# Finer waits in the expert mixtures, unread matmuls in TensorE's gaps, and first loads by quarters

### What does this kernel compute?

```python
for i in range(2):
    mix = retention_mixer(x, ...) if i == 0 else swa_mixer(x, ...)
    x = layer_norm(ALPHA * x + mix, ...)
    ffn = hier_moe(x, ...)            # 4 groups x 4 experts, top-1 group, top-2 experts in it
    x = layer_norm(ALPHA * x + ffn, ...)

# retention_mixer: q, k, v, g = split(x @ w_in); 4 heads; rope; decayed scores; group norm;
#                  (silu(g) * o) @ w_out
# hier_moe, per expert: h = t @ w_in; a, u = split(h)
#                       out += (silu(a) * u * combine) @ w_out
```

### Which lines change?

1. Opening. Before, the sync queue loads the first weight piece, x in two halves, the rest of the first unit, the positions and constants, then the other units. Now x comes in four quarters from ScalarE's queue and the first piece in two halves from the sync queue; the second unit is issued once the third quarter of x is in, the positions after it, most constants two units later. The splits go by the same parts. VectorE computes the rotary angles after the splits of pieces 2 and 3 rather than before the split of piece 2, and the constants at piece 9. The later small loads (decay, parameters, x by rows, 2 MB) move from ScalarE's queue to GpSimd's.
2. Unread matmuls (`keep_busy`): 128x128 bf16 times 256 columns into a PSUM bank that is written anew before it is read. 24 at the start, 32 and 18 around the rank products in each mixture, 52 before attention.
3. Finer waits: `project_vg` waits per bank; the first pairs wait for the gathered tiles that they read; `gathered(r, 2)` moves behind half a product.
4. Order: `project_back` finishes one PSUM bank, signals, then does the other; `transpose_act` goes ahead of `transpose_onehot`, and at the end between the halves of a scatter.
5. Several per-layer semaphores become one each, counted over both layers.

```diff
-            sp.dma_start(ring_low[:, 0, 0:PIECE], d["w_ret_in"][0][:, 0:PIECE]).then_inc(first_piece_in, 16)
             for half in range(2):
-                ks = slice(half * KT // 2, (half + 1) * KT // 2)
-                sp.dma_start(x_staged[:, ks, :], d["x_cols"][:, ks, :]).then_inc(xT_in[half], 16)
+                cols = slice(half * PIECE // 2, (half + 1) * PIECE // 2)
+                sp.dma_start(ring_low[:, 0, cols], d["w_ret_in"][0][:, cols]).then_inc(first_piece_in[half], 16)
 ...
+                if u == 1:
+                    sp.wait_ge(xT_in[2], 16)
 ...
                 for i in range(4):
                     w = piece(HEAD_PIECES * h + 4 * j + i, 2)
                     for t in range(TT):
+                        if i == 0:
+                            bank_free(t)
 ...
+            def keep_busy(bank, n):
+                for _ in range(n):
+                    mm(ps[:, bank, 0:2 * P], ones, tri_ones[:, :], start=True, stop=True)
 ...
                 pe.wait_ge(tri_ready, 1)
-                pe.wait_ge(m["chosen_ready"], 1)
+                keep_busy(3, 32)
+                pe.wait_ge(chosen_ready, L + 1)
 ...
+                keep_busy(3, 18)
                 rounds = load_rounds(pe, L)
 ...
-                    for f in range(FT):
-                        for n in range(2):
+                    for n in range(2):
+                        for f in range(FT):
                             for e in range(2):
 ...
-                    last.then_inc(m["y_done"], 1)
+                        last.then_inc(m["y_done"], 1)
 ...
                         if i == 0:
-                            gathered(r, 0)
+                            evacuated(r, KT // 2 - 2)
+                            evacuated(r, KT // 2 - 1)
                         elif i == 1:
                             gathered(r, 1)
                         elif i == PAIRS // 2 - 1:
-                            gathered(r, 2)
+                            evacuated(r, max(q for q in range(3 * KT) if 5 + q % 3 == 4 + i % 2))
                         hidden(i, 0, r)
+                        if i == PAIRS // 2 - 1:
+                            gathered(r, 2)
                         if i == 0:
                             pe.wait_ge(m["onehot_ready"], 2 * r + 2)
                             gather(r, 1)
+                            gathered(r, 0)
                         else:
+                            transpose_act(i - 1, base)
                             if i == 1:
                                 transpose_onehot(r, 1)
-                            transpose_act(i - 1, base)
 ...
-                    scatter(PAIRS - 2, base)
+                    scatter_half(PAIRS - 2, 0, base)
                     transpose_act(PAIRS - 1, base)
+                    scatter_half(PAIRS - 2, 1, base)
                     project_back(PAIRS - 1, base, r)
                     scatter(PAIRS - 1, base)
 ...
+                keep_busy(7, 52)
                 for t in range(TT):
                     for half in range(2):
                         transpose_x(t, half)
 ...
+            pe.wait_ge(pool_const, 2)
+            for _ in range(KEEP_BUSY):
+                last = mm(ps[:, 7, 0:2 * P], ones, tri_ones[:, :], start=True, stop=True)
+            last.then_inc(busy_done, 1)
             for h in range(HR):
```

More of the change, by code:

```diff
@@ L65 @@
 EVACUATIONS = len(GATHERS) * KT // 2
+X_QUARTERS = 4
+K_QUARTER = KT // X_QUARTERS
+KEEP_BUSY = 24
 RET_UNITS = 2 * (3 * HR + HR)
@@ L252, in build @@
         trig_in = sem("trig_in")
-        xT_in = [sem("xT_in0"), sem("xT_in1")]
-        first_piece_in = sem("first_piece_in")
+        consts_in = sem("consts_in")
+        busy_done = sem("busy_done")
+        first_high = sem("first_high")
+        first_low = sem("first_low")
+        xT_in = [sem(f"xT_in{i}") for i in range(X_QUARTERS)]
+        first_piece_in = [sem("first_piece_in0"), sem("first_piece_in1")]
         x_in = sem("x_in")
@@ L302, in build @@
         pool_const = sem("pool_const")
+        logits_ps = sem("logits_ps")
+        chosen_ready = sem("chosen_ready")
+        rank_ps = sem("rank_ps")
+        rounds_ready = sem("rounds_ready")
+        combine_ready = sem("combine_ready")
+        xn_ready = sem("xn_ready")
+        x_high = sem("x_high")
+        x_low = sem("x_low")
         exp_arg = sem("exp_arg")
@@ L387, in moe_unit_used @@
                 pair, kind = MOE_ORDER[n]
-                used = "h_half" if kind < 2 else "h_done" if kind < 4 else "y_done"
-                sp.wait_ge(M[L][used], r * PAIRS + pair + 1)
+                if kind < 4:
+                    sp.wait_ge(M[L]["h_half" if kind < 2 else "h_done"], r * PAIRS + pair + 1)
+                else:
+                    sp.wait_ge(M[L]["y_done"], 2 * (r * PAIRS + pair + 1))
             def mixture(L, slot_used):
@@ L489, in project_qk @@
                     for half in range(2):
-                        w = piece(HEAD_PIECES * h + 2 * j + half, KT)
+                        if h == 0 and j == 0 and half == 0:
+                            pe.wait_ge(first_low, 1)
+                            w = piece_of(0, KT)
+                        else:
+                            w = piece(HEAD_PIECES * h + 2 * j + half, KT)
                         for k in range(KT):
-                            if h == 0 and j == 0 and half == 0 and k % (KT // 2) == 0:
-                                pe.wait_ge(x_split_low, 1 + 2 * k // KT)
+                            if h == 0 and j == 0 and half == 0 and k % K_QUARTER == 0:
+                                pe.wait_ge(x_split_low, 1 + k // K_QUARTER)
+                                if k == KT // 2:
+                                    pe.wait_ge(w_low, 1)
                             for n, (a, b) in enumerate(SPLIT_PRODUCTS):
@@ L500, in project_vg, with bank_free @@
             def project_vg(h, j):
[L502 to L508, removed]
+                def bank_free(t):
+                    if j == 1 and t == 0:
+                        if h > 0:
+                            pe.wait_ge(vg_done, 4 * h)
+                    elif j == 1:
+                        pe.wait_ge(rope_read, 2 * h + 1)
+                    elif t == 0:
+                        pe.wait_ge(rope_read, 2 * h + 2)
+                    else:
+                        pe.wait_ge(vg_done, 4 * h + 1)
                 for i in range(4):
@@ L637, in mixture @@
                                   w_router[:, L, k, :], start=(k == 0), stop=(k == KT - 1))
[L638 removed]
+                    last.then_inc(logits_ps, 1)
                 pe.wait_ge(tri_ready, 1)
[L641 removed]
+                keep_busy(3, 32)
+                pe.wait_ge(chosen_ready, L + 1)
                 mm(ps[:, 2, 0:NE], tri, chosen[:, 0, :], start=True, stop=True)
@@ L689, in project_back, with scatter_half @@
                                           start=(f == 0), stop=(f == FT - 1))
-                    last.then_inc(m["y_done"], 1)
+                        last.then_inc(m["y_done"], 1)
+                def scatter_half(i, n, base):
+                    pe.wait_ge(m["y_low"], 2 * (base + i) + n + 1)
+                    for t in range(TT):
+                        for part in range(2):
+                            last = mm(ps[:, 2 * t + n, :], onehotT[:, i, t * P:(t + 1) * P],
+                                      y_parts[:, part, n * BANK:(n + 1) * BANK],
+                                      start=(i == 0 and part == 0),
+                                      stop=(i == PAIRS - 1 and part == 1))
+                        if i == PAIRS - 1:
+                            last.then_inc(m["sums_done"], 1)
+                    if n == 1 and i < PAIRS - 1:
+                        last.then_inc(m["scattered"], 1)
                 def scatter(i, base):
                     for n in range(2):
[L695 to L705, removed]
+                        scatter_half(i, n, base)
                 def transpose_onehot(r, half):
@@ L745, in gathered @@
                 def gathered(r, part):
-                    for name in ("gather_act", "gather_dve"):
-                        pe.wait_ge(m[name], r * EVACUATIONS + (part + 1) * KT // 2)
+                    evacuated(r, (part + 1) * KT - 2)
+                    evacuated(r, (part + 1) * KT - 1)
                 with pe.Fori(0, rounds) as r:
@@ L1038, in yT_high_part, with split_x_high, split_first_high @@
                         .then_inc(yT_high, 1)
-            for half in range(2):
-                ks = slice(half * KT // 2, (half + 1) * KT // 2)
-                act.wait_ge(xT_in[half], 16)
+            def split_x_high(i):
+                ks = slice(i * K_QUARTER, (i + 1) * K_QUARTER)
+                act.wait_ge(xT_in[i], 16)
                 af(xT_parts[:, 0, ks, :], x_staged[:, ks, :], ACT.Copy).then_inc(x_split_high, 1)
-                split_high(half)
+            def split_first_high(half):
+                cols = slice(half * PIECE // 2, (half + 1) * PIECE // 2)
```

(76 more changed lines are left out.)

100 lines of the change are left out of this document (46 added, 54 removed).

### What did one profiled run look like?

The page is one execution under the profiler, slowest core; times in us unless marked ns, Lnnn a source line. Parts: engine busy times, 40 slices in busy tenths (PEclk is TensorE's granted clock), DMA queues, the critical chain, the costliest instruction groups (busy, mean ns, idle before and its releaser), DMA issues.

```text
span 587.0 us, 7060 instructions
## 1 busy us (share of the span) xinstructions
PE 528.3 (90%) x2715; PEld 353.8 (60%) x2715; DVE 289.6 (49%) x503; ACT 190.4 (32%) x318; POOL 42.4 (7%) x47
## 2 busy tenths in 40 slices
PE   3889999999999995999999984998995999999980
PEld 3879879789777884545334433876784545334330
DVE  4845767648637676222221129699677222221127
ACT  4535344354435443212111121377542213111110
POOL 0000000000000000070000052000000070000001
PEclk9999999999999996999999997999996999999996
DMA  8998444645435572599999999970430699999901
GB/s 299 416 418 313 154 143 150 209 143 157 170 108 212 157 312 79 215 410 423 374 424 423 419 407 226 346 271 9 145 135 0 237 411 425 372 424 422 420 12 71
DMA packets 22929, 153.51 MB, mean 262 GB/s; under 512 B 3120, under 2 KB 3568, under 8 KB 4848
## 3 DMA queue, kind: packets, MB, share of 16 engines
q1 hardware_dynamic: 21232, 146.14, 66.1%
q0 software_dynamic: 576, 4.19, 1.7%
q10 hardware_dynamic: 1088, 2.72, 1.3%
HBM read 152.00 MB, written 1.05 MB: 261 GB/s over the span
## 4 chain that ended last, share of the span: by engine, by line
PE 83%; DVE 10%; issue 4%; ACT 2%; DMA 1%; POOL 0%; POOLq 0%; DVEq 0%; SPq 0%; ACTq 0%
PE ps L664 19%; PE ps L514 15%; PE ps L686 10%; PE ps L495 7%; PE ps L728 6%; PE ps L698 5%; PE ps L811 5%; PE ps L580 4%; PE ps L591 3%; PE ps L895 2%; DMA z<-in_x_cols 1%; PE ps L674 1%; DVE z L1608 1%; DVE moe_parts L1487 1%; DVE ret_parts L1244 1%
## 5 line engine op out<-in xcount | busy, mean ns | idle before, releaser
L1244 DVE TENSOR_TENSOR ret_parts<-ring_low,ret_parts 128x1024 fp32r<-128x1024 f32 x64 | 78.1, 1224 | 71.3 <-ACT ret_parts L1011 71.2
L664 PE MATMUL ps<-ring_low,moe_work 128*64 128x512 f32 x400 | 100.2, 594 | 3.8 <-issue 1.9
L1011 ACT ACTIVATE ret_parts<-ring_low 128x1024 fp32r<-128x1024 f32 x64 | 67.9, 1062 | 103.1 <-PE ps L514 60.9
L514 PE MATMUL ps<-ret_parts 128*128 128x512 f32 x384 | 90.0, 393 | 1.7 <-issue 1.7
L514 PEld LDWEIGHTS ps<-ret_parts 128*128 128x128 f32 x384 | 71.7, 188 | 17.9 <-issue 3.1
L664 PEld LDWEIGHTS ps<-ring_low,moe_work 128*64 128x64 f32 x400 | 32.0, 137 | 57.0 <-issue 53.8
L1580 DVE TENSOR_TENSOR moe_parts<-ps,moe_parts 128x512 fp32r<-128x512 f32 x32 | 20.6, 686 | 86.7 <-ACT moe_parts L1132 86.7
L1132 ACT ACTIVATE moe_parts<-ps 128x512 fp32r<-128x512 f32 x32 | 17.4, 595 | 137.3 <-PE ps L686 137.3
L495 PE MATMUL ps<-ret_parts 128*128 128x256 f32 x384 | 48.7, 289 | 11.8 <-DVE ret_parts L1244 11.8
L495 PEld LDWEIGHTS ps<-ret_parts 128*128 128x128 f32 x384 | 47.9, 198 | 12.1 <-DVE ret_parts L1244 12.0
L686 PE MATMUL ps<-ring_low,moe_work 128*64 128x512 f32 x176 | 43.8, 598 | 1.8 <-DVE moe_work L1572 1.8
(11 more groups left out here) (193 smaller groups left out, 576.0 us busy)
## 6 DMA issues: line engine op xcount, KB each, us to landing
ring_low<-in_w_moe_in SPq DMA_DIRECT2D x50, 1024.0 KB, 9.0
ring_low<-in_w_ret_in SPq DMA_DIRECT2D x23, 1024.0 KB, 9.2
ring_low<-in_w_moe_out SPq DMA_DIRECT2D x22, 1024.0 KB, 10.4
ring_high<-in_w_moe_in SPq DMA_DIRECT2D x14, 1024.0 KB, 9.3
ring_high<-in_w_moe_out SPq DMA_DIRECT2D x10, 1024.0 KB, 8.2
ring_low<-in_w_ret_out SPq DMA_DIRECT2D x8, 1024.0 KB, 4.8
ln_rows<-in_ln_rows POOLq DMA_DIRECT2D x4, 1024.0 KB, 10.0
ring_low<-in_w_swa_in SPq DMA_DIRECT2D x3, 1024.0 KB, 16.1
```

The source lines that it names most:

```text
L514: last = mm(ps[:, (2 * j + t) % 3, :], xT_parts[:, a, 2 * i + k, t * P:(t + 1) * P], w[:, b, k, :], start=(i == 0 and k == 0 and n == 0), ...
L664: last = mm(ps[e * SLOTS:(e + 1) * SLOTS, 4 + i % 2, :], xsT[:, half * KT // 2 + k, (2 * i + e) * SLOTS:(2 * i + e + 1) * SLOTS], w[e][:, ...
L1011: af(w_parts[:, p % SPLIT_BUFS, 0, :], ring_low[:, u % RET_RING, p % 2 * PIECE:(p % 2 + 1) * PIECE], ACT.Copy).then_inc(w_high, 1)
L1244: tt(w_parts[:, b, 1, :], ring_low[:, u % RET_RING, p % 2 * PIECE:(p % 2 + 1) * PIECE], w_parts[:, b, 0, :].bitcast(F32), ALU.subtract).th ...
```

### How fast was the old version?

| what | before |
|---|---|
| time, median of 3 runs (lowest to highest) | 587.95 us (587.15 to 589.11) |
| profiled execution: own time, and its span | 588.83 us, 587.0 us |
| TensorE matmul busy | 528.3 us, 90% of the span |
| VectorE busy, ScalarE busy | 289.6 us (49%), 190.4 us (32%) |
| chain that ended last, by engine | PE 83%, DVE 10%, issue 4%, ACT 2%, DMA 1% |
| HBM traffic | 261 GB/s over the span; 407 to 423 GB/s inside a mixture |
| granted TensorE clock, mean | 0.965 |
| granted clock 216 to 226 us, 226 to 234 us (before and in the first gather, layer 0) | 0.79, 0.62 |
| granted clock 436 to 446 us, 446 to 453 us (the same, layer 1) | 0.71, 0.68 |
| granted clock 353 to 364 us, 364 to 368 us (before and at the start of attention) | 0.74, 0.50 |
| clock in all stages of steady matmuls | 1.00 |

### What was expected?

TensorE, busy 90% of the span, was taken to bound the kernel. Opening and per-bank waits 4.5 + 2.4, gather clock 4.1, attention 2, overrun -1, mixtures 6 make 18 us: 587.95 becomes about 570, range 563.5 to 576.5.

### What happened to the run time?

The kernel now needs 1.6% less time.

The changed kernel takes 578.91 us (median of 4 executions, 577.89 to 580.98) against 587.7 us for the kernel before in the same rounds: the ratio is 0.984, interval 0.983 to 0.986. That is faster by 1.6%; 570 us had been forecast, and the time lies above the stated range.

The account below looks back on a forecast made before the run.

Parts of the forecast that it names:

- the reordering and the finer waits in the two mixtures: In both layers' mixtures: removed stops and waits give some 3 us per layer, 6 for two.
- the stop before the fourth pair: In the mixtures: TensorE's stop of 0.95 us before the fourth pair goes.
- the first gathered wait: In the mixtures: 0.7 us goes in the first wait for gathered tiles.
- the transposes: In the mixtures: 0.5 us goes in the transposes.
- The weight stream: In the mixtures: near its limit, but TensorE waits for no weights, so none of the gain is taken back.
- the filler, the unread matmuls: At the router: 32 take 3.5 to 4.0 us against waits up to 3.8; held clock gives 2.4 and about 1.7.
- its way to a slower kernel: Filler at half clock overruns by 5, 3 and 3 us, small loads crowd first weights: about 590 us; slower 0.03.
- The attention filler: Before attention: 52 unread matmuls take 5.7 to 6.5 us against 6.0; the held clock gives 2 us.
- The opening: Kernel start: TensorE starts near 7 us, second 48 products near 13, rotary tables give some back; net about 4.5 us.
- The per-bank wait in `project_vg`: In retention at 36.23 us: the 1.74 us stop is covered by the first bank's products, about 1.4 us.
- later heads: In retention: the small gaps between v products of later heads give perhaps 1 us.
- The strongest rival: Rival for the mixtures put back: the gain is the clock the filler holds, 579 to 581 us; no chance given.

### Why was the prediction right in sign and wrong in size?

**The main cause of the gain is the reordering and the finer waits in the two mixtures.** With these alone put back, the kernel took 587.86 us, ratio 0.997 to the kernel before, where the changed one has 0.984. In the traces they are worth 3.34 us per layer up to the last project_back, and about 1.0 us per layer in the last eviction, 8.6 us in all. The forecast had the mechanism and gave it 6 us: the stop before the fourth pair was 0.95 us as read, the first gathered wait 0.94 instead of 0.7, and the transposes with the split scatter some 1.4 instead of 0.5. The weight stream, at 420 GB/s there, took nothing back, as forecast.

**The step that failed: the forecast took the filler, the unread matmuls, to fit into TensorE's waits at the router and to hold the clock.** It put 32 of them at 3.5 to 4.0 us and counted 4.1 us of clock for the two first gathers. In the profiled execution the clock had fallen to 0.50 by 220 us, before the filler's first matmul at 221.5; the products ahead of it were 20 columns wide and had stops between them. The 32 then took 5.99 and 5.47 us. VectorE had the router's choice ready at 224.5 us, and TensorE came to it at 227.5. The gathers did run at the full clock, 4.10 and 4.01 us instead of 6.44 and 5.72, but started 2.9 us later. Without this filler the kernel took 578.74 us, the same as with it (578.91). With 14 and 10 matmuls in place of 32 and 18 it took 575.36 us: the gathers kept the full clock and started no later than before the change. In the seven traces that carry the 32, they ran at the full clock (3.65 us) in 3 of 14 passes. The forecast named the filler at the half clock as its way to a slower kernel, with 3 us of overrun per layer. That overrun came, but beside it stood the mixtures' gain.

**The attention filler brought nothing that the times can tell from zero.** The forecast gave it 2 us. The 52 matmuls ran at the full clock (5.85 us), but the clock fell at about 360 us all the same, in the waits behind them. Without them the kernel took 577.72 us, ratio 0.983. In four of the nine traces that carry this filler the clock stayed at 1.00 through that stretch, and with the changed mixtures it then took 15.1 us, in the others 16.2 to 16.9. So a held clock is worth 1.1 to 1.8 us there, near the forecast's 2, but whether this filler holds it is chance.

**The opening, forecast at 4.5 us, brought nothing.** The start moved from 10.11 to 7.14 us, as forecast. The next 48 products, forecast near 13 us instead of 19.30, began only at about 16.9: the second unit of weights was issued at 9.61 us, once the third quarter of x was in, and landed at 14.52. They were through by 22.9 instead of 25.3 us, but the second head began at 49.49 us (49.13 before). With no clock dip it began at 48.02, and with the old opening beside the new per-bank wait at 48.12. What was left of the early start was given back twice. First, ScalarE holds the fifth piece's split until both rotary tables are done: a stop of 2.29 us, which the forecast had named and priced at about 1.8. Second, and under it, the weights come later. With the tables left out that stop was gone, and the second head still began at 49.39 us, 1.6 us of it by a clock dip: ScalarE then waited 16.6 us in all for weights, and TensorE stood 2.21 us before the g products. The forecast's sum put nothing for this supply; it stood only in its way to a slower kernel. From 5 to 25 us the weights' queue moved 4.12 MB instead of 7.00. About half of the difference was moved by no queue at all, and the DMA engines stood empty from about 9.9 to 10.5 us; the other half went to x and to the small loads, 1.52 MB on GpSimd's queue. What either costs in time was not tried apart.

**The per-bank wait in `project_vg` was right.** The stop of 1.74 us before the g products of the first head became 0.34 us, as forecast (1.4). The further 1 us expected from the same wait in later heads did not come: what looked like gaps of 0.4 to 0.65 us ahead of v in the chain were mostly the 128-column products of the scores (four in 0.61 us), which the list of the longest pieces had left out. A hole in a shortened list is no idle time.

Added up: 8.6 us from the mixtures and 1.4 from the per-bank wait, with fillers and opening together about 1 us below zero, against 9 measured. Against the forecast's 18, the fillers and the opening, forecast at 9.6 together, fell short by some 10.6 us and the later heads by 1, while the mixtures gave 2.6 more. That the mixtures kept the miss to 9 us was luck. The strongest rival, that the kernel's gain was the clock, falls with the first number above: with the mixtures put back and every filler in place the kernel was only 0.3% faster than before.

**What stays open.** With the old opening put back and everything else as changed, the kernel took 574.2 us, and with the router's filler also out 576.77. So the filler seems to have brought 2.6 us there and nothing beside the new opening. The mean clock of the three fastest executions, 0.983 to 0.992, fits a filler that ran at the full clock, but none of these has a trace; whether the old opening makes that likelier or four executions were lucky is not settled. Nor is what the new opening costs, 0 to 2 us: in the seven traces that have it whole or without its own filler the second head began between 48.02 and 49.49 us, with the old one and the per-bank wait at 48.12 and 48.47; by medians without the router's filler the old one was 2.0 us faster, with overlapping intervals. The old opening together with the shorter filler was not tried.

### What carries over to other kernels?

Size unread matmuls for the half clock, not for the full one, against the gap that the slower engine leaves: 14 that end before the other engine is done keep what 32 lose. Where an engine's last product feeds an eviction, finish one bank and signal it before the next, and wait for the tile that is read and not for the whole part; in a stage where one engine is the bound, each such stop is worth its full length. Before an opening is rearranged, add up the bytes that must have landed by the tenth microsecond and by the thirtieth, for a transfer held back to let another pass can leave the DMA engines empty.

### What did the runs show of the hardware that was not expected?

- Whether the clock is up at a given place differs from one execution to the next. Unchanged code (32 matmuls of 256 columns at the router) took 5.63 us in layer 1 of one execution of the changed kernel and 3.65 us in layer 1 of another; the granted clock was 0.50 until 440 us in the first, with 0.65 as the mean over these matmuls, and 1.00 in the second. The kernel before, whose TensorE stands still there for 3.8 us, spread its mean clock over 0.962 to 0.965 only, the changed one over 0.970 to 0.981. The Trainium skill, page "TensorE: Matmul & The Clock Gate", section "What's actually happening", says that the window in which the gate looks at activity is free-running and does not reset when a kernel starts; by that rule, such a spread from one execution to the next is what to expect, and these traces agree.
- The column of the granted clock can read 1.00 in the first microseconds while the matmuls are slow. Without the opening's filler, the first 6 products took 1.65 us at a recorded 1.00; the same 6 took 0.98 us in executions with the filler. From 11 to 14 us, 15 products of 256 columns took 3.0 us, 200 ns each, where 48 of them take 6.02 us (125 ns each) later at the same recorded 1.00; another execution did 14 in that window at a recorded 0.50. The Trainium skill, page "TensorE: Matmul & The Clock Gate", section "What's actually happening", calls the slow state the default that activity releases; the pace agrees with that and the column does not. In an opening, the clock is to be read from the pace of the products.
- A gap of 2.3 us in TensorE's work, from 22.9 to 25.2 us, was followed by a granted clock of 0.51 in one execution (7 products of 512 columns in 2.8 us) and of 1.00 in another (12 products).
